# Two 64x64 tiles of each half of TensorE in use at once: a chunked recurrence with half of its products written across, and its inverses completed beside it

## The diff under test

1. `products` becomes a generator that gives two products at a time (one for each half) and takes `across`: with 1, half `hh`'s result goes to the other 64 partitions of PSUM. z, u and out are written across, s, the turned operands and the pair products stay. `side_by_side` issues the steps of two such generators in turn.
2. Three pairs of generators are issued so: turned operands of the next chunk beside z; pair products of the next chunk beside u; out beside s. Regions are dealt out anew, so that what runs side by side writes to different banks.
3. y, x and the last product with the inverse become one: u = full inverse by z. The 32x32 off-diagonal block of each inverse is made by two products of 32 moving columns (`off_first`, `off_second`), for two chunks at a time, in the even chunks 0 to 12 (and once ahead of chunk 0); ACT copies them (one copy per stream after the first, two after the second). The blocks now are negative inverses (`eye` is negated).
4. For it `inverses_out` makes a transposed copy of the blocks on ACT and issues two more DMAs, and `inverses_in` six DMAs instead of four for a stream.
5. Everything that meets a half from across is swapped once: `w_all`, the inverses, bonus, gates, the group norm's parameters and the rows of `w_out`. `w_all` and the halves of bonus and gate are loaded by two DMAs instead of one each.
6. `JOB_FILLS` becomes `((0, 24), (6, 6))`: 6 matmuls after u and 6 after out. `head_mean` moves ahead of u, `head_variance` behind the second fill. ACT copies out from region 10; z now waits for that copy.

```diff
-JOB_FILLS = ((0, 0, 0, 0, 0, 24), (6, 0, 0, 6, 0, 0))
+JOB_FILLS = ((0, 24), (6, 6))
...
-            def products(dst, *terms):
+            def products(done, dst, across, *terms):
                 for j in range(2):
-                    for hh in range(2):
-                        r = slice(64 * hh, 64 * hh + 64)
-                        for t, (a, b) in enumerate(terms):
-                            ins = mm(dst[r, j, :], a(r, j), b(r, j), start=t == 0, stop=t == len(terms) - 1)
-                return ins
+                    for t, (a, b) in enumerate(terms):
+                        for hh in range(2):
+                            r = half_of(hh)
+                            ins = mm(dst[half_of(hh ^ across), j, :], a(r, j), b(r, j), start=t == 0, stop=t == len(terms) - 1)
+                        if j and t == len(terms) - 1:
+                            ins.then_inc(*done())
+                        yield
+            def side_by_side(straight, across):
+                straight, across = iter(straight), iter(across)
+                while next(straight, 1) is None or next(across, 1) is None:
+                    next(across, 1)
...
+            def off_first(g, s):
+                for k in range(4):
+                    c, j = 2 * g + k // 2, k % 2
+                    for hh in range(2):
+                        r = half_of(hh)
+                        ins = mm(region(s, 3).rearrange("p j (e c) -> p (j e) c", c=B)[r, k, :], w_all[r, 2 * s + j, c, :],
+                                 inv_all[r, s, c, j, B:], start=True, stop=True)
...
+            def off_second(g, s):
+                for k in range(4):
+                    c, j = 2 * g + k // 2, k % 2
+                    for hh in range(2):
+                        r, to = half_of(hh), slice(64 * (1 - hh), 64 * (1 - hh) + B)
+                        ins = mm(region(s, 11).rearrange("p j (e c) -> p (j e) c", c=B)[to, k, :], f_m[r, s, k, :],
+                                 inv_all[r, s, c, j, B:], start=True, stop=True)
...
             pe.wait_ge(*d_ri.at(0, "s"))
+            pe.wait_ge(*d_ri.at(0, "off0"))
+            for s in range(2):
+                pe.wait_ge(inv_in[s], 16 * 6)
+                pe.wait_ge(*a_tr.at(0, "t", s))
+                for _ in off_first(0, s):
+                    pass
+            for s in range(2):
+                pe.wait_ge(*a_of.at(0, "f", s))
+                for _ in off_second(0, s):
+                    pass
...
+                    if c:
+                        pe.wait_ge(*a_r.at(c - 1, "out", s))
+                    if c == 0 or c % 2 and more:
+                        pe.wait_ge(*a_of.at((c + 1) // 2, "n", s))
+                    side_by_side(straight_beside_z(s),
+                                 products(lambda: p_r.inc("z", s), region(s, 8), 1, (now(kap, s), mine(state, s)),
+                                          (part(pairs, s, 0), part(turns, s, 2))))
+                if c in GN_MEANS:
+                    head_mean(0, GN_MEANS.index(c))
...
+                for s in range(2):
+                    pe.wait_ge(*d_r.at(c, "z", s))
+                    side_by_side(pair_products(c + 1, s) if more else (),
+                                 products(lambda: p_r.inc("u", s), region(s, 9), 1, (inverse, mine(z_m, s))))
                 if c:
                     fill(JOB_FILLS[c > 1][0])
...
+                for s in range(2):
+                    pe.wait_ge(*d_r.at(c, "u", s))
+                    if more:
+                        pe.wait_ge(*a_tr.at(c + 1, "t", s))
+                    if next_off:
+                        pe.wait_ge(*a_of.at(next_off, "f", s))
+                    side_by_side(products(lambda: p_r.inc("s", s), region(s, 3), 0, (part(turns, s, 1), part(turns, s, 2)),
+                                          (part(turns, s, 0), mine(u_m, s))), across_beside_s(s))
                 if c:
                     fill(JOB_FILLS[c > 1][1])
                     if c in GN_VARS:
                         head_variance(0, GN_VARS.index(c))
...
             def inverses_out(b):
...
+                A(blk_xt[b][:], blk_x[b][:].rearrange("p r t -> p t r"), ACT.Copy).then_inc(*a_xt.inc("turned"))
+                act.wait_ge(*a_xt.at(b, "turned"))
+                for hh in range(2):
+                    act.dma_start(xt_scr[b, hh].rearrange("c i t r -> (c i) (t r)"), blk_xt[b][64 * hh:64 * hh + B].rearrange("p t r -> p (t r)"))\
+                        .then_inc(x_out[b], 16)
             def inverses_in(b):
-                act.wait_ge(x_out[b], 16)
+                act.wait_ge(x_out[b], 16 * 3)
                 for hh in range(2):
+                    act.dma_start(inv_all[64 * (1 - hh):64 * (1 - hh) + B, b, :, :, B:].rearrange("p c i t -> p (c i) t"),
+                                  xt_scr[b, hh].rearrange("c i t r -> t (c i) r")).then_inc(inv_in[b], 16)
```

More of the change, by code:

```diff
@@ L804, in _ @@
                     pe.wait_ge(*a_tr.at(c, "t", s))
[L805 removed]
+                    if c:
[7 more added lines that the diff above has]
+                    head_mean(0, GN_MEANS.index(c))
+                if more and (c + 1) % (NCH // GR) == 0:
+                    pe.wait_ge(chunks_in[(c + 1) // (NCH // GR)], 16 * 4)
+                inverse = lambda r, j: inv_all[r, s, c, j, :]
+                for s in range(2):
+                    pe.wait_ge(*d_r.at(c, "z", s))
+                    side_by_side(pair_products(c + 1, s) if more else (),
+                                 products(lambda: p_r.inc("u", s), region(s, 9), 1, (inverse, mine(z_m, s))))
                 if c:
@@ L810, in _, with across_beside_s @@
                             next(gate_steps)
-                    if c in GN_MEANS:
-                        head_mean(0, GN_MEANS.index(c))
-                if more:
-                    if (c + 1) % (NCH // GR) == 0:
-                        pe.wait_ge(chunks_in[(c + 1) // (NCH // GR)], 16 * 3)
-                    pair_products(c + 1, 0)
-                for s in range(2):
-                    if c == 0:
-                        pe.wait_ge(inv_in[s], 16 * 4)
-                    inverse = lambda r, j: inv_all[r, s, c, j, :]
-                    pe.wait_ge(*d_r.at(c, "z", s))
-                    products(region(s, 9), (inverse, mine(z_m, s))).then_inc(*p_r.inc("y", s))
+                def across_beside_s(s):
+                    yield from products(lambda: p_o.inc("out", s), region(s, 10), 1, (mine(state, s), now(r_, s)),
+                                        (part(turns, s, 2), part(pairs, s, 2)), (mine(u_m, s), part(pairs, s, 1)))
+                    if next_off:
+                        yield from off_second(next_off, s)
@@ L823, in _ @@
                 if c:
                     fill(JOB_FILLS[c > 1][1])
-                if more:
-                    turn_chunk(c + 1, 0)
-                for s in range(2):
-                    pe.wait_ge(*d_r.at(c, "y", s))
-                    if c % (NCH // GR) == 0:
-                        pe.wait_ge(*d_ri.at(0, f"off{c // (NCH // GR)}"))
-                    products(region(s, 10), (lambda r, j: w_all[r, 2 * s + j, c, :], mine(y_m, s))).then_inc(*p_r.inc("x", s))
-                if c:
-                    fill(JOB_FILLS[c > 1][2])
@@ L834, in _ @@
-                if more:
-                    pair_products(c + 1, 1)
-                for s in range(2):
-                    inverse = lambda r, j: inv_all[r, s, c, j, :]
-                    pe.wait_ge(*d_r.at(c, "x", s))
-                    products(region(s, 11), (inverse, mine(x_m, s))).then_inc(*p_r.inc("u", s))
-                if c:
-                    fill(JOB_FILLS[c > 1][3])
-                if more:
-                    turn_chunk(c + 1, 1)
-                for s in range(2):
-                    pe.wait_ge(*d_r.at(c, "u", s))
-                    products(region(s, 8), (part(turns, s, 1), part(turns, s, 2)), (part(turns, s, 0), mine(u_m, s))).then_inc(*p_r.inc("s", s))
@@ L847, in _ @@
-                if c:
-                    fill(JOB_FILLS[c > 1][4])
                     if c in GN_VARS:
                         head_variance(0, GN_VARS.index(c))
-                for s in range(2):
-                    if c:
-                        pe.wait_ge(*a_r.at(c - 1, "out", s))
-                    if more:
-                        pe.wait_ge(*a_tr.at(c + 1, "t", s))
-                    products(region(s, 7), (mine(state, s), now(r_, s)), (part(turns, s, 2), part(pairs, s, 2)),
-                             (mine(u_m, s), part(pairs, s, 1))).then_inc(*p_r.inc("out", s))
```

145 lines of the change are left out of this document (93 added, 52 removed).

## The computation

```python
def step(S, inp):
    r_t, w_t, k_t, v_t, kk_t, a_t = inp
    sa = jnp.einsum('bhvk,bhk->bhv', S, -kk_t)
    S = (S * w_t[:, :, None, :] + sa[..., None] * (kk_t * a_t)[:, :, None, :]
         + v_t[..., None] * k_t[:, :, None, :])
    return S, jnp.einsum('bhvk,bhk->bhv', S, r_t)
```

## Baseline

| | |
|---|---|
| median of 3 runs | 1910.8 us (1906.48 to 1914.53) |
| the profiled execution | 1916.23 us |
| its span on the slowest core (core 0) | 1914.4 us |
| spans of the 8 cores | 1901.4 to 1914.4 us |
| TensorE busy | 1773.1 us, 93% of the span |
| VectorE busy | 1210.3 us, 63% |
| ScalarE busy | 451.6 us, 24% |
| GpSimd busy | 625.2 us, 33% |
| first z product to last product of the recurrence | 387.4 to 606.9 us of the span |

### Profiler output for the unedited kernel

The page is one execution under the profiler, slowest core; times in us unless marked ns, Lnnn a source line. Parts: engine busy times, 40 slices in busy tenths (PEclk is TensorE's granted clock), DMA queues, the critical chain, the costliest instruction groups (busy, mean ns, idle before and its releaser), DMA issues.

```text
span 1914.4 us, 24585 instructions; the slowest of 8 cores (1901.4 to 1914.4 us)
## 1 busy us (share of the span) xinstructions
PE 1773.1 (93%) x10670; PEld 1351.7 (71%) x10670; DVE 1210.3 (63%) x1225; ACT 451.6 (24%) x578; POOL 625.2 (33%) x246
## 2 busy tenths in 40 slices
PE   6999998899899799999999999999996999988896
PEld 4777776678776557877878787787873676464673
DVE  5476789533343677878788787878876542231782
ACT  4444300021243252000000000000003610232673
POOL 2534344412212534454444445444442252000000
PEclk9999999999999899999999999999997999889898
DMA  5122342441223511111111111111110022905790
GB/s 158 44 94 83 105 138 77 133 158 42 78 85 110 211 43 44 45 44 46 54 44 45 55 45 45 49 50 45 44 55 23 22 84 76 347 23 190 246 335 35
DMA packets 72971, 174.57 MB, mean 91 GB/s; under 512 B 22040, under 2 KB 28568, under 8 KB 72864
## 3 DMA queue, kind: packets, MB, share of 16 engines
q1 hardware_dynamic: 43104, 137.18, 21.9%
q10 hardware_dynamic: 29760, 35.82, 5.6%
HBM read 153.55 MB, written 19.40 MB: 90 GB/s over the span
## 4 chain that ended last, share of the span: by engine, by line
PE 77%; DVE 12%; ACT 5%; issue 3%; DMA 2%; POOL 1%; ACTq 1%; SPq 0%; DVEq 0%; POOLq 0%
PE ps L579 45%; PE ps L1011 5%; PE ps L976 4%; PE ps L1105 4%; PE ps L694 3%; PE ps L744 2%; DVE blk_x L1324 2%; DVE blk_t L1321 2%; PE ps L892 2%; PE ps L879 2%; PE ps L932 2%; PE ps L601 1%; PE ps L1054 1%; PE ps L721 1%; PE ps L982 1%
## 5 line engine op out<-in xcount | busy, mean ns | idle before, releaser
L541 POOL TENSOR_TENSOR w_hi<-w_raw,cst 128x1024 fp32r<-128x1024 f32 x120 | 300.4, 2503 | 920.7 <-PE ps L579 575.8
L579 PE MATMUL ps<-u_hi,w_hi 128*128 128x512 f32 x1072 | 340.1, 399 | 30.5 <-DVE u_lo L1156 18.7
L579 PE MATMUL ps<-u_lo,w_hi 128*128 128x512 f32 x1072 | 333.7, 393 | 0.0
L579 PE MATMUL ps<-u_hi,w_lo 128*128 128x512 f32 x1072 | 332.9, 392 | 0.0
L550 POOL TENSOR_TENSOR w_lo<-w_raw,w_hi 128x1024 fp32r<-128x1024 f32 x120 | 315.9, 2632 | 9.4
L579 PEld LDWEIGHTS ps<-u_hi,w_hi 128*128 128x128 f32 x1072 | 202.3, 190 | 81.0 <-issue 21.4
L579 PEld LDWEIGHTS ps<-u_lo,w_hi 128*128 128x128 f32 x1072 | 203.4, 190 | 43.1
L579 PEld LDWEIGHTS ps<-u_hi,w_lo 128*128 128x128 f32 x1072 | 203.4, 190 | 43.0
L1514 DVE TENSOR_TENSOR o<-o,ps 128x1024 f32<-128x1024 f32 x160 | 195.4, 1221 | 37.9 <-PE ps L579 31.8
L2029 ACT ACTIVATE f_hi<-sq 128x1024 fp32r<-128x1024 f32 x22 | 23.3, 1061 | 476.2 <-DVE sq L1519 476.2
L579 PE MATMUL ps<-f_hi,w_hi 128*128 128x512 f32 x336 | 111.9, 414 | 0.0
(11 more groups left out here) (340 smaller groups left out, 2867.1 us busy)
## 6 DMA issues: line engine op xcount, KB each, us to landing
w_raw<-weights SPq DMA_DIRECT2D x120, 512.0 KB, 3.7
ring<-own_weights SPq DMA_DIRECT2D x114, 512.0 KB, 7.5
x<-xT SPq DMA_DIRECT2D x8, 512.0 KB, 12.1
o_scr<-o_st ACTq DMA_DIRECT2D x16, 256.0 KB, 2.0
o<-o_scr ACTq DMA_DIRECT2D x2, 2048.0 KB, 18.3
h<-xT ACTq DMA_DIRECT2D x8, 512.0 KB, 8.3
bon_scr<-q ACTq DMA_DIRECT2D x4, 512.0 KB, 2.6
kap_scr<-k_st ACTq DMA_DIRECT2D x4, 512.0 KB, 3.4
```

The source lines that it names most:

```text
L541: return nc.gpsimd.tensor_tensor(dst, src, ones, ALU.mult)
L579: ins = mm(acc[:, c], w[s][:, k, :], x[:, c], start=start and j == 0, stop=stop and j == 2)
```

## On the chip

| | before | after |
|---|---|---|
| median of 4 runs each on one chip | 1911.6 us | 1875.0 us (1874.04 to 1879.66) |
| the profiled execution | 1916.23 | 1879.66 |
| its span, slowest core | 1914.4 | 1877.9 (core 5; the others from 1855.7) |
| TensorE busy | 1773.1 | 1724.0 |

What follows compares the result with a forecast made beforehand. TensorE, busy 93% of the span, was taken as the bound, its work rather than its waits. The terms summed to -42.7 us, from 1916.2 to 1873.5, or 1868 on the scale of the runs; range 1857 to 1908.

Steps and rivals of the forecast that it cites:

- A: Main forecast: all four array tiles run at once, a record every 14.6 ns; 1868 us (1857 to 1885), chance 0.60.
- B: Rival: dispatch cannot start a record every 14.6 ns; at 24 ns the total is 1884 us; chance 0.14.
- C: Rival: two tiles of one half share their stream, so across runs after straight; 1903 us, chance 0.16.
- D: Rival: weight loads for a half's second tile lie bare, making it slower; 1950 us (1938 to 1973), chance 0.10.
- 0.93 for y and x: Two of three inverse products gone, 0.93 us a chunk, within the 3.27 less in each of chunks 1 to 14.
- the sets: Off-diagonal block products, six sets in chunks 2 to 12 at 1.4 us of TensorE each: +8.4 us.
- waits ahead of jobs and for y: TensorE's waits for ACT's job copy and the convolution output's low part go, -10 us; those for y, -1.
- chunk 0: First chunk of the recurrence, from 10.70 us to 8.0 with its set, copies and low clock: -2.7 us.
- chunk 15: Last chunk: two of three inverse products gone, s under out, small gaps between them gone: -2.1 us.
- start of the recurrence: Ahead of it, an added copy, writes and reads on ACT's queue delay the spill: +3 us (1.5 to 5).
- first set, up to z: Before the first z, two rounds of TensorE and ACT at a low clock: +2.5 us (1.5 to 5).
- the risk of the group norm: Chunks 10, 11 and 13: means wait for ACT's `Ln` with less work covering it: +2 us (0 to 6).

Runs made afterwards that it cites:

- e_straight: Changed kernel with nothing written across and nothing swapped; order, fused inverse and sets stay; median 1907.7 us, ratio to before 0.9973.
- the second traces: Both kernels traced again unaltered: the kernel before at 1912.1 us total, the changed kernel in runs of 1875.6 to 1879.29 us.
- e_best2: Changed kernel with chunk-group loads in eight parts, last spill ahead of second inverses' reads, first bonus and gate halves in four pieces; 1866.98 to 1872.4 us, ratio 0.9779.
- e_serial: Changed kernel with each pair's products issued one after the other, all straight steps before all across steps; 1888.98 and 1894.42 us, ratio 0.9884.

## Looking back

### Why the total lay in the range, and which terms were off

*What bounds, and the mechanism of A,* held. Four tiles run at once, at the 14.6 ns a record that I took (14.6 to 15 measured); B (24 ns), C (tiles of one half in turn) and D (bare weight loads) are all excluded by the timeline, and e_straight shows the price. Its own arithmetic was 6.49 us less 4.15, **2.34 a chunk** for the writes across; measured 2.1 to 2.4 in the chunks 1 to 6, 8, 9, 12 and 14, less in those that wait for other things (1.3 in chunk 11, nothing in chunk 10). What the prediction booked under the same heading, 0.93 for y and x, no run takes alone. Where the forecast weighed it, the Trainium skill, "TensorE: Matmul & The Clock Gate", "Wait — 56ns, not 53.3ns?", has starts about 25 ns apart at the least: within one tile they are 58 ns apart here, across tiles two start within 0.01 to 0.04 us, and the mean is 14.6. The Trainium skill, the same page, section "Part 3: Packing small matmuls — row/col tiling", has loads overlap only where the row group differs. That is not borne out for fp32 64x64 tiles: the tiles that alternate share it, and their loads are hidden all the same (the 40 records of a stream take 0.75 us, 0.70 at the pace of the longer partner alone).

*Term by term* (medians of the cores, the waits from the profiled cores; forecast, then measured):

| | forecast | measured |
|---|---|---|
| chunks 1 to 14 together | -43.4 | -44.5 (197.0 to 152.5) |
| of that, the sets | +8.4 | +12 |
| of that, waits ahead of jobs and for y | -11 | -10.2 (11.0 to 0.8) |
| chunk 0 | -2.7 | +6.6 |
| chunk 15 | -2.1 | -5.4 (12.0 to 6.6) |
| start of the recurrence | +3 | +5.6 (375.6 to 381.2; +4.5 in the second traces) |
| first set, up to z | +2.5 | +2.0 |

The end of the recurrence moved by -36.7 (600.8 to 564.1) and the median of the runs by -36.6. That the total came within 7 us of 1868 is in part luck: the forecast had chunk 0 and the start 12 us too short, and chunk 15 3 us too long.

*The chunks 1 to 14* came out to a microsecond, but with errors that cancel, which is luck. The sets were undersized: the 1.4 for their records was right, the 0.4 to 0.5 that four of them cost besides was not in it, and seven chunks pay where six were booked (chunk 11 is 1.4 shorter without them). Chunk 10 was some 5 us worse than without its wait (17.3 against the 12.3 of e_best2) for a cause that the prediction did not name: it put the risk of the group norm on `Ln` (the means wait 2.1 where they had 2.4), while those 5 us came from a load of gate halves that shorter chunks no longer covered. As against that the plain chunks gained more than 3.27: chunk 4 went from 12.1 to 7.6 without its set. What the surplus is, beyond the waits named, was not taken apart.

*The step that failed is chunk 0.* It counted matmuls and copies (8.0; with the DMA idle, one core of e_best2 measured 8.1), and missed that TensorE's instructions have to arrive too, at two places of this chunk, and that it lies under the loads: the earlier trace rows had the DMA share at 1.05 there, and the timeline of before already has a hole by "issue" in this chunk, which the prediction passed over:

```profile
394.93 0.34 PE L694 MATMUL ps<-turns 64*64 64x64 f32 x4 [2.03 <-issue]
```

In the changed kernel the same loads cost 6 to 7 us (16.5 against 9.3 to 10.5 wherever they lie elsewhere): two holes of 2.2 to 5.4 us on seven of the cores, where the kernel before has one of 1.3 to 2.6 on each. Why more than before was not tried.

*The start.* +3 against 5.6: the transposed copy on ACT took 2.02 us where a copy of as many elements elsewhere (`own_hi`, 128x1024) takes 1.06, and the issue of the spill behind it took 6.08 us where it had taken 3.61, with DMA engines 0.86 busy from 378 to 386. The wait for the queue was seen, its size was not. Three more steps held: hardly a wait ahead of jobs (0.8 us in all), the first set, and nothing given back later by what follows the recurrence.

### What to carry to other kernels

Small products that use one diagonal of the array can be paired with others written to the opposite half of PSUM at no cost in array time; what then counts is how many records still lie alone. When a stretch gets shorter, list what its old length covered, bulk loads above all, and look for holes "by issue" inside runs of independent matmuls. Count the records ahead of them on several cores: if the count is the same, TensorE waits there for its instructions, and a bulk load that lies under such a place makes the hole long. Spread such loads in pieces behind steps of the work; moving them as a block only moves the hole.

### What the runs showed of the hardware

- Matmuls of different tiles start out of program order (e_serial: six records after z's first), two of them within 0.01 to 0.04 us of each other.
- On two tiles, 32 moving columns in fp32 cost 21 to 24 ns a record, 64 cost 29.2.
- Between small matmuls TensorE stands by "issue" at fixed places, some 125.5 matmul records apart, for up to 5.87 us beside bulk loads (5.44 in the first trace of the changed kernel) and for 2.28 us with nothing on the DMA engines but one packet of instructions. On the profiled cores each hole of over a microsecond ends 1.3 to 1.6 us after the end of a 16 KB packet of instructions.
- A hole is paid twice. Ahead of the first of chunk 0 the granted clock was 1.00, behind it 0.50 (1.2 GHz), as two stretches of the changed kernel show (columns as in the earlier trace rows); six records of pair products took 0.64 us there (403.23 to 403.87), 0.32 in chunk 4 (452.81 to 453.13):

```profile
394.80:396.60 1.80, 1.80 (x95) 1.80 (x97) 0.29 (x1) 0.67 (x2) 0.00 (x0) 1.00 1.11 311
402.30:405.50 3.20, 3.18 (x63) 3.18 (x66) 0.35 (x2) 0.83 (x3) 0.00 (x0) 0.50 1.11 195
```
